# Three feed-forward stages in pairs of 512-column chunks, two pairs in five by seven block products

### Which function is being tuned?

```python
D_MODEL, SEQ, D_FF, DEPTH = 1024, 256, 2816, 2

def _swiglu_ffn(h, w_in, w_out):
    gu = h @ w_in                       # 256x1024 times 1024x5632
    gate, up = jnp.split(gu, 2, axis=-1)
    return (jax.nn.silu(gate) * up) @ w_out

def reference(...):
    for i in range(DEPTH):
        x = x + 0.5 * _swiglu_ffn(_rmsnorm(x, ffn_norm[i, 0]), ffn_w_in[i, 0], ffn_w_out[i, 0])
        h = _rmsnorm(x, mix_norm[i])
        m = _conformer_conv(h, ...) if i % 2 == 0 else _diff_attention(h, ..., i)
        x = x + m
        x = x + 0.5 * _swiglu_ffn(_rmsnorm(x, ffn_norm[i, 1]), ffn_w_in[i, 1], ffn_w_out[i, 1])
    return x
```

### What was edited?

In the last three FFN stages chunk 0 stays as it was, except that its gated values are transposed by TensorE; the other ten chunks become five pairs of 512 gate and 512 up columns. For three of the pairs (plain) the products are the same ones in another order. For the other two, x and the weights are split into 2x2 blocks and the eight block products become seven, with sums of blocks in place of some factors: VectorE adds weight blocks in their raw buffers (four sums of 128x2048 a pair), the sums are rounded and split like loaded weights (a "form" is a loaded or summed unit so split; such a pair has nine forms where a plain one has six), and five combinations of 128x512 bring the products together. The sums of x are made once a stage and hold one of the six places of the ring, so five are left for forms; the raw buffers grow from three to six, in memory that is free in these stages.

The sixteen transposes a chunk become one VectorE transposition of 32x32 blocks a pair and sixteen ScalarE copies of 32 partitions that put the blocks into place. Rounding and rests in these stages go by whole units (128x2048) instead of halves. TensorE's second half of the x transposes at the start of such a stage waits also for ScalarE's copies of x from `pt` (`keep`). The loops over chunks of all four FFN stages are unrolled. The diff, cut to its core:

```diff
+FAST = (2, 3, 5)
+MODES = ('plain', 'blocks', 'plain', 'blocks', 'plain')
+DOUBLES = len(MODES)
+BLOCKS = 7
+SUMS = 4
+ORDER = [('b11', 'b21', 'b12', 'b22', 'wa'),
+         ('b11', 'u1', 'u2', 'wa', 'b22', 'u3', 'b21', 'u4', 'wb'),
+         ('b11', 'b21', 'b12', 'wa', 'b22', 'wb'),
+         ('b11', 'u1', 'u2', 'wa', 'b22', 'u3', 'b21', 'u4', 'wb'),
+         ('b11', 'b21', 'b12', 'b22', 'wa', 'wb', 'wc', 'wd')]
...
+        places = [q for q in range(RING) if q != self.mixed_at[s]]
+        every = range(SLOTS)
+        self.unit(range(RAW), places)
+        self.unit(range(RAW), places)
+        for d in range(1, DOUBLES + 1):
+            b, m = len(self.forms), len(self.sums)
+            assert b == n0 + PAIR_AT[d]
+            if not by_sums(d):
+                for k in range(len(ORDER[d - 1])):
+                    self.unit(range(RAW) if d == 1 and k == 0 else every, places)
+                continue
+            at = {name: b + k for k, name in enumerate(ORDER[d - 1])}
+            l11 = self.load(every, at["u4"], (("rest", at["u4"]),))
+            l12 = self.load(every, at["u3"], (("rest", at["u3"]),))
+            l22 = self.load(every, at["b22"], (("rest", at["b22"]),))
+            lwa = self.load(every, at["wa"], (("rest", at["wa"]),))
+            l21 = self.load(every, at["b21"], (("rest", at["b21"]),))
+            lwb = self.load(every, at["wb"], (("rest", at["wb"]),))
+            s11, s12, s22, swa, s21, swb = (self.loads[n][0] for n in (l11, l12, l22, lwa, l21, lwb))
+            self.sums += [(s11, s12, l12), (s12, s22, l22), (s11, s22, l22), (s11, s21, l21)]
+            for of, n, slot in (("load", l11, s11), ("sum", m, s11), ("sum", m + 2, s11), ("load", lwa, swa), ("load", l22, s22),
+                                ("sum", m + 1, s12), ("load", l21, s21), ("sum", m + 3, s11), ("load", lwb, swb)):
+                self.form(of, n, slot, places)
+            self.ring[self.mixed_at[s]] = at["u3"]
...
+            def by_blocks(s, hidden_ready, left):
+                u, i = UNIT0[s], FAST.index(s)
+                def product(n, stationary, bank, first):
+                    unit_ready(n)
+                    hi, lo = hi_of(n), lo_of(n)
+                    for k in range(4):
+                        cols = slice(k * BANK, (k + 1) * BANK)
+                        s_hi, s_lo = stationary(k)
+                        mm = pe.matmul(bank, s_hi, hi[:, cols], start=first and k == 0, stop=False, skip_group_check=not first)
+                        if k == 0:
+                            mm.then_inc(unit_begun, 1)
+                        pe.matmul(bank, s_hi, lo[:, cols], start=False, stop=False, skip_group_check=not first)
+                        mm = pe.matmul(bank, s_lo, hi[:, cols], start=False, stop=k == 3, skip_group_check=not first)
+                    mm.then_inc(product_ready, 1)
...
+                def seconds(p, last=False):
+                    hidden_ready(p)
+                    second_unit(s, u + SECOND_AT[p], left(p % 2), p == 0, last)
+                def by_sums_pair(d):
+                    g, q = pair_index(s, d), sums_before(s, d)
+                    pe.wait_ge(gates_done, 2 * g - 1)
+                    product(form_at(s, d, "b11"), x_block(0, 0), pg[:, 0, :], True)
+                    pe.wait_ge(mixed_lo_done, 4 * i + 4)
+                    if by_sums(d - 1):
+                        pe.wait_ge(combined_done, 5 * q - 2)
+                    else:
+                        pe.wait_ge(pair_gated, 2 * g - 1)
+                    product(form_at(s, d, "u1"), mixed(2), pt[:, 0, :], True)
+                    if by_sums(d - 1):
+                        pe.wait_ge(combined_done, 5 * q)
+                    else:
+                        pe.wait_ge(pair_gated, 2 * g)
+                    product(form_at(s, d, "u2"), mixed(1), pt[:, 1, :], True)
+                    seconds(2 * d - 3)
+                    pe.wait_ge(combined_done, 5 * q + 1)
+                    product(form_at(s, d, "b22"), mixed(3), pt[:, 0, :], False)
+                    pe.wait_ge(combined_done, 5 * q + 2)
+                    product(form_at(s, d, "u3"), mixed(0), pt[:, 1, :], False)
+                    pe.wait_ge(kept_done, q + 1)
+                    product(form_at(s, d, "b21"), x_block(0, 1), pg[:, 0, :], False)
+                    pe.wait_ge(combined_done, 5 * q + 4)
+                    product(form_at(s, d, "u4"), x_block(1, 1), pt[:, 1, :], False)
+                    seconds(2 * d - 2)
+                def turn_first():
+                    pe.wait_ge(chunk_out, 2 * (OUT0[s] + 1))
+                    for k in range(2):
+                        for t in range(TT):
+                            mm = pe.transpose(acc[:, 1, (2 * k + t) * P:(2 * k + t + 1) * P], wide[:, k, t, :], ident)
+                    mm.then_inc(hid_turned, 1)
+                def plain_pair(d):
+                    g = pair_index(s, d)
+                    if g:
+                        pe.wait_ge(gates_done, 2 * g)
+                    half_unit(form_at(s, d, "b11"), 0, pg)
+                    half_unit(form_at(s, d, "b21"), 1, pg)
+                    if d == 1:
+                        pe.wait_ge(x_kept, 4 * i + 4)
+                    if g:
+                        pe.wait_ge(pair_gated, 2 * g)
+                    half_unit(form_at(s, d, "b12"), 0, pt)
+                    if d == 1:
+                        turn_first()
+                    if 1 < d < DOUBLES:
+                        seconds(2 * d - 3)
+                    half_unit(form_at(s, d, "b22"), 1, pt)
+                    if d == DOUBLES:
+                        seconds(2 * d - 3)
+                    seconds(2 * d - 2)
+                for d in range(1, DOUBLES + 1):
+                    if by_sums(d):
+                        by_sums_pair(d)
+                    else:
+                        plain_pair(d)
+                seconds(2 * DOUBLES - 1)
+                seconds(2 * DOUBLES, True)
...
+            def round_form(n):
+                if not PLAN.whole[n]:
+                    round_half(n, 0)
+                    round_half(n, 1)
+                    return
+                weights_there(n)
+                nc.scalar.copy(hi_of(n)[:, :], raw_of(n)).then_inc(hi_done, 1)
...
+                def keep_first(d):
+                    act.wait_ge(product_ready, ready_before(s, d) + 1)
+                    act.wait_ge(mixed_lo_done, 4 * i + 4)
+                    nc.scalar.copy(kept_sum, pg[:, 0, :]).then_inc(kept_done, 1)
+                def gates_of(d, t):
+                    g = pair_index(s, d)
+                    if not by_sums(d):
+                        act.wait_ge(product_ready, ready_before(s, d) + t + 1)
+                    elif t == 0:
+                        act.wait_ge(product_ready, ready_before(s, d) + 6)
+                    else:
+                        act.wait_ge(combined_done, 5 * sums_before(s, d) + 5)
+                    if t == 0 and moves_before(s, d):
+                        act.wait_ge(pair_moved, moves_before(s, d))
+                    nc.scalar.activation(gated_by[:, t * BANK:(t + 1) * BANK], kept_sum if t and by_sums(d) else pg[:, t, :], ACT.Silu,
+                                         scale=rstd[:, s, t:t + 1]).then_inc(gates_done, 1)
+                def move(d, half=None):
+                    k0, k1 = (0, 4) if half is None else (2 * half, 2 * half + 2)
+                    act.wait_ge(blocks_turned, turn_index(s, d) + 1)
+                    act.wait_ge(h_lo_done, FCH * f + 2 * d - 1)
+                    for q in range(4):
+                        for b in range(4):
+                            mm = nc.scalar.copy(
+                                hidden_turned[b * 32:(b + 1) * 32, k0:k1, :].rearrange("p k (t a n) -> p k t a n", t=TT, a=4)[:, :, :, q, :],
+                                gated_by[q * 32:(q + 1) * 32, (4 * b + k0) * 64:(4 * b + k1) * 64].rearrange("p (k t n) -> p k t n", t=TT, n=32))
+                    mm.then_inc(pair_moved, 1)
...
+                move(1)
+                hidden_pair(1)
+                round_form(u + 11)
+                keep_first(2)
+                round_form(u + 12)
+                round_form(u + 13)
+                hidden_pair(2)
+                round_form(u + 14)
+                round_form(u + 15)
+                round_form(u + 16)
+                round_form(u + 17)
+                gates_of(2, 0)
+                round_form(u + 18)
+                round_form(u + 19)
+                gates_of(2, 1)
+                move(2)
+                hidden_pair(3)
+                round_form(u + 20)
+                round_form(u + 21)
+                round_form(u + 22)
...
+                def sum_weights(d, j):
+                    m = PLAN.sum0[s] + SUMS * BEFORE[d] + j
+                    out, second, n = PLAN.sums[m]
+                    slot, landed, _ = PLAN.loads[n]
+                    dve.wait_ge(raw_ready[slot], 16 * landed)
+                    if j == 1:
```

(271 more changed lines are left out.)

399 lines of the change are left out of this document (293 added, 106 removed).

### Where does the old version spend its time?

How to read it: one execution, slowest core, us unless ns; L and a number is a source line. 1 busy time by engine, 2 the same in 40 slices (tenths; PEclk the granted TensorE clock), 3 DMA queues, 4 the chain that set the end, 5 groups by cost and what they waited for, 6 DMA issues and landing times.

```text
span 950.0 us, 12305 instructions
## 1 busy us (share of the span) xinstructions
PE 943.8 (99%) x4392; PEld 778.6 (82%) x4392; DVE 762.9 (80%) x1447; ACT 495.2 (52%) x777; POOL 102.3 (11%) x94
## 2 busy tenths in 40 slices
PE   9999999999999999999999999999999999999998
PEld 7888888888978888888888888888778888888887
DVE  5778887879989887878788787877777888878782
ACT  6644353468755454444555344445778745444440
POOL 0100000068802000000000000001333100000000
PEclk9999999999999999999999999999999999999999
DMA  9876555544547636364554636353434545364521
GB/s 326 334 284 238 205 181 216 209 176 148 185 165 248 229 139 259 132 241 157 222 184 163 251 132 254 145 226 134 172 117 150 179 177 219 135 240 158 225 84 45
DMA packets 29548, 182.47 MB, mean 192 GB/s; under 512 B 3520, under 2 KB 3904, under 8 KB 9408
## 3 DMA queue, kind: packets, MB, share of 16 engines
q1 hardware_dynamic: 27360, 175.19, 48.9%
q0 software_dynamic: 2144, 6.70, 2.3%
HBM read 180.83 MB, written 1.05 MB: 191 GB/s over the span
## 4 chain that ended last, share of the span: by engine, by line
PE 98%; DMA 0%; DVE 0%; POOL 0%; ACT 0%; issue 0%; SPq 0%
PE pg L563 17%; PE pg L571 17%; PE pg L567 17%; PE acc L563 13%; PE acc L571 13%; PE acc L567 13%; PE pt L786 2%; PE pt L667 1%; PE acc L893 1%; PE pt L912 1%; DMA raw<-in_units 0%; PE acc L615 0%; PE pt L874 0%; PE acc L620 0%; PE acc L623 0%; PE pt L697 0%
## 5 line engine op out<-in xcount | busy, mean ns | idle before, releaser
L1397 DVE TENSOR_TENSOR w_lo<-raw,w_hi 128x1024 fp32r<-128x1024 f32 x304 | 356.4, 1221 | 18.2 <-ACT w_hi L985 16.9
L985 ACT CAST w_hi<-raw 128x1024 fp32r<-128x1024 f32 x314 | 311.2, 1046 | 20.7 <-DMA raw<-in_units 20.6
L563 PE MATMUL pg<-w_hi,a_hi 128*128 128x512 f32 x720 | 282.6, 392 | 0.0
L571 PE MATMUL pg<-w_hi,a_lo 128*128 128x512 f32 x720 | 280.3, 389 | 0.0
L567 PE MATMUL pg<-w_lo,a_hi 128*128 128x512 f32 x720 | 280.2, 389 | 0.0
L1497 DVE STREAM_TRANSPOSE mix<-hs 32x128 f32<-32x128 f32 x592 | 179.2, 303 | 8.9
L563 PEld LDWEIGHTS pg<-w_hi,a_hi 128*128 128x128 f32 x720 | 135.2, 188 | 28.7 <-issue 1.4
L571 PEld LDWEIGHTS pg<-w_hi,a_lo 128*128 128x128 f32 x720 | 135.2, 188 | 28.1
L567 PEld LDWEIGHTS pg<-w_lo,a_hi 128*128 128x128 f32 x720 | 135.3, 188 | 27.4
L1030 ACT ACTIVATE hs<-pg,rstd 128x256 f32<-128x256 f32 x80 | 37.8, 475 | 160.0 <-PE pg L571 160.0
L1489 DVE SCALAR_TENSOR_TENSOR hs<-pg,rstd,hs 128x256 f32<-128x256 f32 x80 | 38.2, 483 | 101.7 <-ACT hs L1030 101.7
(11 more groups left out here) (161 smaller groups left out, 745.7 us busy)
## 6 DMA issues: line engine op xcount, KB each, us to landing
raw<-in_units SPq DMA_DIRECT2D x157, 1024.0 KB, 5.2
diags<-in_conv_diags SPq DMA_DIRECT2D x8, 512.0 KB, 4.2
raw<-in_units SPq DMA_DIRECT2D x12, 256.0 KB, 7.0
diags<-in_conv_diags POOLq DMA_DIRECT2D x4, 512.0 KB, 4.8
gain<-in_ffn_norm POOLq DMA_DIRECT2D x3, 512.0 KB, 4.8
xs<-in_x SPq DMA_DIRECT2D x4, 256.0 KB, 8.3
gain<-in_mix_norm POOLq DMA_DIRECT2D x2, 512.0 KB, 5.5
xg<-in_conv_b_in POOLq DMA_DIRECT2D x2, 512.0 KB, 4.1
```

The source lines that it names most:

```text
L563: mm = pe.matmul(dst[j], stat_hi, m_hi, start=first, stop=False)
L571: mm = pe.matmul(dst[j], stat_lo, m_hi, start=False, stop=last)
L985: nc.scalar.copy(w_hi[n % RING][:, cols], raw[n % RAW][:, cols]).then_inc(hi_done, 1)
L1397: nc.vector.tensor_tensor(w_lo[n % RING][:, cols], raw[n % RAW][:, cols], w_hi[n % RING][:, cols].bitcast(F32), ALU.subtract).then_inc(lo_ ...
```

### How fast was the old version?

| quantity | before |
|---|---|
| three timed runs | 951.21, 951.60, 951.65 us |
| span of the profiled execution (first to last instruction) | 950.0 us |
| granted TensorE clock, mean | 0.999 |
| TensorE matmul (PE) busy | 943.8 us, 99%, 4392 instructions |
| VectorE (DVE) busy | 762.9 us, 80% |
| ScalarE (ACT) busy | 495.2 us, 52% |
| DMA moved | 182.47 MB, mean 192 GB/s |
| chain of waits that ended last | PE 98% of the span |
| TensorE's listed waits for other engines | 1.4 + 1.0 + 0.6 us |

### What was expected?

TensorE was taken to set the time, its chain of waits being 98% matmuls: 951.6 - 16.3 for removed matmuls + 3 for stage entries = 938.3 us. Predicted 938 us, range 934.5 to 948.

### What happened to the run time?

Change in run time: -1.6%.

The kernel after the change takes 936.42 us (median of four runs, 936.19 to 936.71) against 951.4 us (951.02 to 951.65): a ratio of 0.9841, 95% interval 0.9827 to 0.9855, which is 15.0 us less (13.8 to 16.5 by the interval).

A forecast was written before the change was run, and what follows sets the result against it.

The forecast's parts named there:

- The main cause: TensorE, six pairs by sums: twelve fewer 512-column matmuls a pair, 72 in all at 0.227 us, take 16.3 us off the path.
- The size: Three changed stages' entries: TensorE's second transposes wait for ScalarE's copies of x, about 1 us each, 3 us in all.
- The load: VectorE: 39 us a sum pair against TensorE's 30.0, spread to about 30 and 29 with the plain pair; no stall in most pairs.
- the ring of five forms: Ring in the changed stages: its five forms can carry VectorE's load, spread to about 30 and 29 us.
- ScalarE, estimated at 28.5 us a pair by sums: ScalarE in a sum pair: nine roundings, sixteen copies and six small operations, some 28.5 us, close but under.
- The other side: Sum pairs: in-order waits keep VectorE from working ahead, 39 us each, six times 9 us of stalls, 989 us; slower 0.11.
- the 0.11 chance of a slower kernel: Whole kernel: chance 0.11 of slower, beside faster 0.85 and same 0.04.
- The copies were priced at 0.38 us: ScalarE in a sum pair: sixteen block copies of about 0.38 us each.

### Why was the prediction right?

- The main cause. It was predicted that twelve 128x512 matmuls fewer in each of the six pairs that make seven block products for eight (pairs by sums) take 72 x 0.227 = 16.3 us off an engine that was busy all the time. That is what happened: 951.4 us became 936.42, and with the same number of matmuls put back into the changed kernel it took 953.05 us, 1.0009 times the kernel before on the same chip (0.9999 to 1.0018). Nothing else in the change is needed to explain the time.
- The size. The three stages were expected to lose 1 us each at their start, where the second turns of x wait for ScalarE's copies. That term was mis-sized: the trace has no wait of TensorE at any of these starts, and the three stages became 5.41, 5.22 and 5.4 us shorter where their matmuls account for 5.4 each. Without the term the forecast would have been 935.3 us, 1.1 below the measured time, so that its 938 came out 1.6 too high. A part of that 1.1 us is in stages that do the same work as before: the third stage starts 0.3 us later, and attention takes 0.2 us longer.
- The load. VectorE was estimated at 39 us of work for a pair by sums that lasts 30, and it was said that the work spreads to about 30 us there and 29 in the plain pair, since the sums are made mostly in the pair before, and that the ring of five forms carries it. In the first such pair of the third stage VectorE was busy 26.7 us of 29.95, in the plain pair behind it 28.8 of 32.5; three of the first four sums were issued before the pair began, and no form was late. ScalarE, estimated at 28.5 us a pair by sums, was busy 26.2 and 23.2 in the two of this stage.
- The other side. The strongest way to a loss was that in-order waits on products and block moves stall each pair by sums, 989 us. It did not come, but it was nearer than the 0.11 chance of a slower kernel says. The forecast compared sums of work and did not follow the chain from gate to hidden value: in the first pair by sums of each changed stage gating, block transpose, sixteen copies in 6.6 us, rounding and rest end 0.10 us before TensorE needs them. That this was enough was not foreseen by any step of the forecast; so far it was luck. With twelve more copies a pair the kernel took 1008.8 us, slower than before the change, and with each weight sum made twice 977.5 (one run each). With 54 further matmuls taken away it fell only to 931.8 us, 4.7 us for 12.2.
- The copies were priced at 0.38 us from a copy that reads PSUM; from SBUF to SBUF they took 0.404 us for 256 elements and 0.296 for 128. The Trainium skill, page "VectorE: DVE Perf Modes", section "The TRN2 errata — SBUF-src ops pay a fixed extra latency per instruction", gives ScalarE a cost of 224 cycles plus the elements at 1.2 GHz for SBUF to SBUF, which makes an estimated 400 and 293 ns: these rows agree. Of the 0.404 us some 0.19 do not depend on the size, an estimate from the two rows (0.108 us for 128 elements): about 3 of the 6.6 us of sixteen copies. A rounding of 2048 elements on all 128 partitions took 1.91 us.

### What carries over to other kernels?

On an engine that is busy for its whole span, instructions taken away are worth their start-to-start distance as long as it does not begin to wait for the others: here 15.0 of 16.3 us for the first 72 matmuls, and 4.7 of 12.2 for 54 more. Putting as many back is the clean test that nothing else paid. Before work is moved to other engines, follow the longest chain through them to the instruction that needs its end, and read the margin there: average load said there was room (VectorE 80%, ScalarE 68% busy), while one chain had 0.1 us. What was then added to that chain became a stall nearly in full: 4.97 us of copies, 4.76 us of idle time.

### What did the runs show of the hardware?

A stall of TensorE can cost more than its length. With twelve more copies a pair TensorE idled 4.76 us and then ran at a granted clock of 0.50 between 342.4 and 347.7 us, the lower level of 1.2 GHz, with two matmuls every 0.85 us instead of 0.45. With the sums made twice a shorter wait of 1.97 us was followed by the same: the clock was 0.50 from 325.8 to 329.1 us. It does not follow every stall. In the same run the clock was 1.00 from 515.1 to 520 us, behind another wait of 1.97 us, and from 412.5 to 417 us, behind one of 3.18. What decides between them these runs do not show.

The Trainium skill, page "TensorE: Matmul & The Clock Gate", section "HAM oscillation — how this bites in real kernels", describes this as a re-throttled clock after idle gaps, with a penalty of its own. The runs here agree on the two levels and on the penalty; they do not bear out a rule by the length of the gap alone, since 1.97 us was followed by the lower clock once and 3.18 us was not.
